# A gather of rows is issued only when the fourth last gather has landed

### Which function is being tuned?

```python
PEER_BLOCK = 128
def one_block(xb):                       # 128 tokens, d = 1024
    q = (xb @ w_q).reshape(PEER_BLOCK, PEER_HEADS, 2, PEER_HALF)
    ...
    idx = jnp.take_along_axis(cand_i, pos, axis=-1)          # 128 x 8 heads x 16
    wts = jax.nn.softmax(top_s, axis=-1).astype(xb.dtype)
    act = jax.nn.gelu(jnp.einsum('thkd,td->thk', u_tab[idx], xb)) * wts
    return jnp.einsum('thk,thkd->td', act, v_tab[idx])
```

### What was edited?

One more wait stands before each gather: `place` is the running number of the gather, and the semaphore of the gather with that number less four must have reached the value that its landing sets.

```diff
         row = m.GR.take(table, l, u, j)
         self.wait_ge(m.dve.at("index", l, u), *m.GR.emptied(table, l, u, j))
+        before = m.GR.place.get((table, l, u, j), 0) - 4
+        if before >= 0:
+            self.wait_ge(m.GR.landed(*m.GR.names[before]))
         self.e.indirect_dma_start(row, None, m.A[f"p_{table}"], bass.IndirectOffsetOnAxis(
             ap=m.IDX[:, u % 4, j:j + 1], axis=0)).then_inc(*m.GR.landing(table, l, u, j))
```

### What does the profiler show before the change?

The page is one execution under the profiler, slowest core; times in us unless marked ns, Lnnn a source line. Parts: engine busy times, 40 slices in busy tenths (PEclk is TensorE's granted clock), DMA queues, the critical chain, the costliest instruction groups (busy, mean ns, idle before and its releaser), DMA issues.

```text
span 3625.0 us, 34897 instructions
## 1 busy us (share of the span) xinstructions
PE 2599.7 (72%) x12824; PEld 1190.7 (33%) x12824; DVE 2063.4 (57%) x5112; ACT 518.7 (14%) x1007; POOL 1521.2 (42%) x1609
## 2 busy tenths in 40 slices
PE   6688877665566765655679475556655898999998
PEld 1233222111112321211154221112311485766765
DVE  0357777656667667866313477667889446222411
ACT  1111011101012211100022111001120113020200
POOL 0035566646666666666500156665566310000000
PEclk8889888878668887667789677667876899999999
DMA  8789999999999999999822589998999876677677
GB/s 310 262 306 364 357 392 377 403 401 402 366 364 371 366 367 364 345 367 372 317 104 87 201 332 400 367 366 320 395 372 329 305 279 255 212 256 253 221 247 263
DMA packets 363160, 1154.25 MB, mean 318 GB/s; under 512 B 33713, under 2 KB 33969, under 8 KB 361965
## 3 DMA queue, kind: packets, MB, share of 16 engines
q0 software_dynamic: 231632, 847.42, 61.7%
q1 hardware_dynamic: 130940, 304.36, 23.5%
q10 hardware_dynamic: 416, 0.23, 0.0%
HBM read 1150.74 MB, written 1.15 MB: 318 GB/s over the span
## 4 chain that ended last, share of the span: by engine, by line
PE 36%; DVE 26%; DMA 19%; POOL 8%; issue 8%; ACT 2%; another core or an unknown queue 2%; SPq 0%; DVEq 0%; ACTq 0%; POOLq 0%
DVE BIG L1960 10%; DMA BIG<-in_p_v_dram,IDX 9%; POOL BIG L2364 8%; PE PS L1093 6%; PE PS L1159 6%; PE PS L1363 6%; PE PS L1381 6%; DMA BIG<-in_p_u_dram,IDX 6%; PE PS L1257 2%; PE PS L1351 2%; DVE SC L2158 1%; DMA WR<-in_w_mod_dram 1%; PE PS L1121 1%; DVE I L1884 1%
## 5 line engine op out<-in xcount | busy, mean ns | idle before, releaser
L1159 PE MATMUL PS<-BIG,DG 64*64 64x512 f32 x6144 | 1059.3, 813 | 647.4 <-DMA BIG<-in_p_v_dram,IDX 493.7
L2364 POOL DMA_INDIRECT BIG<-in_p_u_dram,IDX x768 | 739.0, 962 | 1014.9 <-ACT SCU L1526 245.1
L1960 DVE CUSTOM_DVE_ANT_0 BIG<-BIG,PS 128x1024 f32<-128x1024 f32 x768 | 927.7, 1214 | 305.6 <-DMA BIG<-in_p_u_dram,IDX 257.6
L2364 POOL DMA_INDIRECT BIG<-in_p_v_dram,IDX x768 | 739.0, 962 | 339.3 <-issue 171.8
L1159 PEld LDWEIGHTS PS<-BIG,DG 64*64 64x64 f32 x6144 | 275.7, 168 | 1317.8 <-issue 1154.2
L1093 PE MATMUL PS<-WR,HT 128*128 128x512 f32 x640 | 294.6, 614 | 9.6 <-DMA WR<-in_a_w_in_dram 6.2
L1363 PE MATMUL PS<-HT,WR 128*128 128x128 f32 x2048 | 254.4, 284 | 4.9 <-DVE mv L1808 4.4
L1363 PEld LDWEIGHTS PS<-HT,WR 128*128 128x128 f32 x2048 | 245.2, 199 | 15.1 <-issue 9.0
L1381 PE MATMUL PS<-WR,BIG 128*128 128x512 f32 x512 | 225.3, 595 | 0.0
L1093 PEld LDWEIGHTS PS<-WR,HT 128*128 128x128 f32 x640 | 122.2, 196 | 173.8 <-issue 164.0
L1381 PEld LDWEIGHTS PS<-WR,BIG 128*128 128x128 f32 x512 | 96.6, 191 | 116.9 <-issue 116.6
(11 more groups left out here) (320 smaller groups left out, 2709.8 us busy)
## 6 DMA issues: line engine op xcount, KB each, us to landing
WR<-in_mlp_w_dram SPq DMA_DIRECT2D x128, 1024.0 KB
WR<-in_w_mod_dram SPq DMA_DIRECT2D x48, 1024.0 KB
WR<-in_b_w_in_dram SPq DMA_DIRECT2D x18, 1024.0 KB
WR<-in_a_w_in_dram SPq DMA_DIRECT2D x16, 1024.0 KB
WR<-in_p_w_q_dram SPq DMA_DIRECT2D x16, 1024.0 KB
BIG<-in_p_u_dram,IDX POOLq DMA_INDIRECT x768
BIG<-in_p_v_dram,IDX POOLq DMA_INDIRECT x768
BIG<-in_dsa_w_dram POOLq DMA_DIRECT2D x12, 1024.0 KB, 7.6
```

The costliest lines, as they stand in the source:

```text
L1159: mm = self.e.matmul(pv[64 * i:64 * i + 64, 2 * r + n, :], dg[p, :], row[p, n * 512:n * 512 + 512], start=h == 0 and j == 0, stop=h == 7 a ...
L1960: self.e.tensor_tensor_reduce(row, row, xp, 1.0, 0.0, ALU.mult, ALU.add, m.ACTV[:, u % 4, j:j + 1]).then_inc(*self.done("dot", l, u, j))
L2364: self.e.indirect_dma_start(row, None, m.A[f"p_{table}"], bass.IndirectOffsetOnAxis(ap=m.IDX[:, u % 4, j:j + 1], axis=0)).then_inc(*m.GR.l ...
```

### What were the times without the change?

| what | value |
|---|---|
| time, median of 3 runs (us) | 3506.03 (3505.9 to 3513.93) |
| span of the profiled execution (us) | 3625.0 |
| PE busy (us) | 2599.7 (72%) |
| DVE busy (us) | 2063.4 (57%) |
| POOL busy (us) | 1521.2 (42%) |
| bytes moved by GpSimd's DMA queue (MB) | 847.42 |
| bytes moved by the other large queue, of SyncE (MB) | 304.36 |

### Did it help?

The edit cost 10.8% of the run time.

The kernel takes 3888.02 us (3883.93 to 3894.27) beside 3509.98 us for the kernel before on the same chip, a ratio of 1.1078 with a 95% interval of 1.1062 to 1.1094. The change costs 378 us.

The account below looks back on a forecast made before the run. The prediction took the supply of gathered rows as the bound: 1536 x 0.10 = 157 us if landing time held, a quarter of it, 39 us, remaining on top of 3506 us, giving 3545 us, between 3495 and 3640 us.

Parts of the forecast that it names:

- bind in bursts: At gathers in bursts: about 5.3 were under way and four are allowed, so the added wait would hold gathers back.
- the supply of rows: In the two stages that gather table rows: the bound; TensorE idle 493.7 us for gathered rows before the weighted sums.
- four gathers keep the DMA engines fed when nothing else is in the way: At the gathers: 4.29 us landing after a pause / 4 = 1.07 us, below the 1.23 us of issue.
- a quarter of the bound remains: On the path of the row gathers: 157 / 4 = 39 us lost, since TensorE and VectorE wait for rows there.
- The bound of 157 us: Over 1536 gathers: if landing kept taking 6.54 us, spacing 1.63 us, 0.10 us over 1.53; 3663 us in all.
- The 1.53 us for each gather: From 500 to 1300 us before the change: 245 + 277 GpSimd instructions, nearly all gathers, in 800 us.
- the 5.3 gathers under way: In a burst before the change: 6.54 us from issue to landing / 1.23 us between gathers, about 5.3.
- The strongest way to the other side: At the gathers: all above 4.92 us was queueing; time stays 3506 us or falls to some 3490; faster 0.17, within 0.3% 0.25.

### Why was the prediction wrong?

**What was forecast, and what came.** The prediction said 3545 us, between 3495 and 3640 us, slower because a wait on the fourth last gather would bind in bursts. The time is 3888 us. The direction held, and so did the kind of cause: a wait for landings that slows the supply of rows. What did not hold is that four gathers keep the DMA engines fed when nothing else is in the way, and so the size: 378 us were lost and not 39 us.

**The main cause, stated outright.** Four gathers under way at a time can't carry the rate that the kernel needs. A gather takes 5.9 us (median; the mean is 6.1 us, both over the 591 gathers whose landing the trace has) from the start of its issue to its landing, and after a landing about 0.75 us pass before the gather that waited for it starts. So I estimate that four give one gather in (6.1 + 0.75) / 4 = 1.71 us. Between 500 and 1700 us GpSimd issued 353 + 353 = 706 gathers, one in 1.70 us. With the wait on the twelfth last gather instead, which never held anything up in earnest, the kernel took 3508 us, and in the same stretch GpSimd issued 432 + 417 = 849 gathers, one in 1.41 us.

Over the whole of the two layers that gather rows the loss for each gather is a little smaller. From the first gather of the first layer to its last, the trace of the changed kernel shows 1788.6 us, and that of the kernel with the wait on the twelfth last 1522.3 us; in the second layer 883.9 us against 766.8 us. That is 266 + 117 = 383 us more for 2 x 768 gathers, or 0.25 us for each; 378 us were measured. The rest of the kernel takes no longer: between the two layers 270.4 us against 276.7 us, and from the last gather to the end 760.8 us against 762.1 us.

The gathers from 500 to 1700 us, among the groups of instructions of that stretch (busy us, mean ns, idle us before and what ended it): first with the wait on the twelfth last, then in the changed kernel.

```profile
L2367 POOL DMA_INDIRECT BIG<-in_p_v_dram,IDX x432 | 411.9, 953 | 164.5 <-issue 82.0 <-DVE ACTV L1960 58.4 <-DVE DG L1979 2.4
L2367 POOL DMA_INDIRECT BIG<-in_p_u_dram,IDX x417 | 400.9, 961 | 221.6 <-PE PS L1159 106.0 <-issue 97.8 <-DVE WT L1946 13.6
```

```profile
L2367 POOL DMA_INDIRECT BIG<-in_p_v_dram,IDX x353 | 338.6, 959 | 302.6 <-DMA BIG<-in_p_v_dram,IDX 103.7 <-issue 22.3 <-DVE I L1884 21.6
L2367 POOL DMA_INDIRECT BIG<-in_p_u_dram,IDX x353 | 333.4, 944 | 224.3 <-DMA BIG<-in_p_u_dram,IDX 127.1 <-issue 79.7 <-DVE ACTV L1960 4.9
```

The instructions of the line that issues a gather, with the wait on the twelfth last (ns min/median/max, first and last start in us), and below them how long GpSimd waited for landings (us, times):

```profile
L2367 POOL DMA_INDIRECT BIG<-in_p_v_dram,IDX x768: 932/937/1834, 223.5 to 2745.3; - x192
...
  POOL BIG L2367: 8.2, 27
```

In the changed kernel that wait is 505.6 us in 452 cases. GpSimd's waits for a buffer that TensorE still reads went the other way: first the rows with the wait on the twelfth last, then those of the changed kernel (us, times, longest).

```profile
POOL BIG L2367 <- PE PS L1159: 210.9, 139, 6.4
...
POOL BIG L2367 <- DMA BIG<-in_p_u_dram,IDX: 6.7, 22, 0.3
POOL BIG L2367 <- DMA BIG<-in_p_v_dram,IDX: 1.5, 5, 0.3
```

```profile
POOL BIG L2367 <- DMA BIG<-in_p_u_dram,IDX: 267.7, 271, 5.3
...
POOL BIG L2367 <- DMA BIG<-in_p_v_dram,IDX: 213.3, 169, 5.2
...
POOL BIG L2367 <- PE PS L1159: 6.8, 7, 2.9
```

The buffers that TensorE frees used to hold GpSimd back for 210.9 us and now hold it back for 6.8 us: TensorE is ahead of the supply. That also bears on whether slower matmuls add to the loss. The weighted sums do run longer: 893 ns for a matmul against 776 ns with the wait on the twelfth last. From 900 to 1300 us the granted clock was 0.61 against 0.83, a mix of the 1.2 and 2.4 GHz levels, while TensorE waited longer for rows (829.5 us against 601.0 us over the whole kernel). But GpSimd hardly waits for the buffers they free. No run changed the clock alone, so that the slower matmuls cost nothing is argued and not shown.

**The step that failed** is "I estimate that a quarter of the bound remains, 157 / 4 = 39 us". The bound of 157 us was 0.10 us for each of 1536 gathers, for the case that landing kept taking the 6.54 us seen in a burst. Both factors were too small: the quarter took off 118 us that are there, and even the whole bound is 221 us short of the 378 us.

- *How much of the landing time is queueing (the quarter).* After a pause a gather had landed in 4.29 us. The prediction divided that by four, found 1.07 us, less than the 1.23 us in which GpSimd can issue a gather, and concluded that four keep the engines fed when nothing else is in the way. But with four under way the median is 5.9 us, with three 5.2 us; 4.29 us is close to the shortest of all, 4.2 us with four and 4.1 us with three. Most of the landing time is there whatever is queued. So four fall short even where nothing is in the way. From 1100 to 1200 us the changed kernel loaded no weights, and all but 0.05 MB went through GpSimd's queue. There it issued 32 + 32 gathers, one in 1.56 us, and the engines moved 327 GB/s; with the wait on the twelfth last they moved 397 to 403 GB/s from 500 to 1700 us. Two lines on the DMA queues of the changed kernel from 1100 to 1200 us:

```profile
DMA packets 8970, 32.69 MB, mean 327 GB/s; under 512 B 999, under 2 KB 999, under 8 KB 8966
...
q0 software_dynamic: 8966, 32.64, 92.2%
```

- *The hop from a landing to the next issue (the bound).* Some 0.75 us of the 6.85 us of the loop stood nowhere in the sum; that is 0.19 us for each gather.
- *The pace to compare with (the bound).* The 1.53 us for each gather came from 500 to 1300 us of a profiled execution 115 us longer than the timed runs. With the wait on the twelfth last GpSimd ran 252 + 298 = 550 instructions in that stretch, one in 1.45 us; in the changed kernel it ran 217 + 250 = 467, one in 1.71 us. So the spacing grew there not by 0.10 us but by 0.26 us, and nearly all of it shows in the time, as it would in a loop that passes the wait of one gather on to the next.

**What held.** The limit was rightly put at the supply of rows. The 5.3 gathers under way that the prediction worked out are near the knee: with a limit of six the kernel takes 3515 us (ratio 1.0012), with five 3595 us (1.0233), with four 3888 us (1.1078), with three 4364 us. That is in part luck, as the 5.3 rest on one landing of 6.54 us in one burst. With the wait on the twelfth last the median is 10.2 us, which at one gather in 1.41 us makes an estimate of some seven under way. The strongest way to the other side was that GpSimd would only wait before the issue instead of the rows after it. That is what happens at six and not at four: at six GpSimd waits 134.8 us for landings, in 185 cases, and TensorE waits no longer for rows (552.9 us against 601.0 us with the wait on the twelfth last).

**The fastest gathers.** The shortest time from the start of the issue to the landing is 4.1 us, with three under way, and GpSimd's own instruction takes 0.94 us of it. The section "Anatomy of one DMA — SWDGE (gpsimd) path" of the Trainium skill's page "DMA: Bandwidth & Descriptors" gives 2.0 us + bytes / 436 GB/s for one DMA, most of the fixed part being the confirmation that the last byte has landed. For 524,288 bytes that makes an estimate of 3.2 us by that page. The trace lies above it: by 0.9 us for the fastest gather, and by 2.7 us for the median with four under way.

### What carries over to other kernels?

A limit on transfers under way sets a rate: limit x bytes / (landing time at that limit + hop to the next issue). Work it out with the mean landing time under that limit, not with the shortest, and compare it with the pace of an undisturbed execution; first see that the profile's span is the timed one. Here it came out at both limits whose landing times the traces have: with four 1.71 us for each gather against 1.70 us in the trace, and with three, where the mean is 5.4 us, (5.4 + 0.75) / 3 = 2.05 us against 800 us for 185 + 199 = 384 instructions, 2.08 us. Past the knee a deeper queue buys nothing here: with six under way this kernel is within 0.3% of the one limited only by its thirteen buffers, so a limit there would have been harmless, and one of four is not.

### What did the runs show of the hardware that was not expected?

- The DMA engines' busy share is no measure of what they move. From 900 to 1300 us it read 0.93 at 329 GB/s with four gathers under way and 1.01 at 396 GB/s with six: a tenth of the share against a fifth more bytes. An engine that reads as nearly full was not.
- Landing time is no measure of harm. With the wait on the twelfth last gather a gather took 10.2 us (median) to land, and the kernel was 380 us faster than with 5.9 us.
- An extra wait that is already met costs GpSimd nothing that shows here: 36023 instructions instead of 34897, and a ratio of 0.9989.
